# Chunk-scan decays from cumulative logs in stacked wide matmuls, with the surrounding waits rearranged

### Which function is being tuned?

```python
cum = jnp.cumsum(log_a.reshape(b, n, c, h), axis=2).swapaxes(2, 3)
seg = jnp.exp(jnp.where(causal, cum[..., :, None] - cum[..., None, :], -jnp.inf))
scores = jnp.einsum('bnihd,bnjhd->bnhij', q, k) * seg
y_intra = jnp.einsum('bnhij,bnjhe->bnihe', scores, v)
...
q_in = q * jnp.exp(cum).swapaxes(2, 3)[..., None]
y_inter = jnp.einsum('bnihd,bnhde->bnihe', q_in, s_prev)
...
dt = jax.nn.softplus(dt_raw + dt_bias);  log_a = dt * -jnp.exp(a_log)
...
cq, ckv, kr = jnp.split(h @ w_in, ...)          # latent attention
q = (rms_norm(cq, q_norm_w) @ w_uq);  ckv = rms_norm(ckv, kv_norm_w)
k_nope = einsum('bsc,chd->bshd', ckv, w_uk);  v = einsum('bsc,chv->bshv', ckv, w_uv)
```

### What was edited?

The cumulative logs of all four chunks are made once (`cumulative_logs`, 8 matmuls in the middle of a projection), split in a high and a low part, and copied row by row by DMA into `CUR`, where a head's 128 values lie along the free axis. A decay tile is then the sum of row values and negated column values, from stacked operands, in four matmuls of 512 columns, and a mask is added by four more. The row scales are chosen from the same rows by `SEL`. ScalarE's masked logs and GpSimd's widened logs go. The load of the retention decays now waits for the last decay step, as the place is shared. Two weight splits move into the softplus chain of VectorE; half of a rotation and the scaling of the sample state move. In the latent attention the norm sums are made in strips of 32 rows and spread by matmuls after the root, the rotary keys are copied by ScalarE and not by GpSimd, and reads of keys, values and the last two sample turns are shared between VectorE and ScalarE.

```diff
@@ def pe (scan)
-            pe.wait_ge(law_done, c + 1)
-            for h8 in range(8):
-                mm = nc.tensor.matmul(PS[:, b + 2 + h8 // 4, (h8 % 4) * P:(h8 % 4 + 1) * P], LAW[:, h8].rearrange("p g s -> p (g s)"),
-                                      UPTO, start=True, stop=True)
+            pe.wait_ge(cur_loaded, 16 * 2 * NTT)
+            for half in range(2):
+                for g in range(2):
+                    mm = nc.tensor.matmul(PS[:, b + 2 + half, :], SEL[:, c, 64 - 64 * g:192 - 64 * g],
+                                          CUR[0:64, 1024 * g + 512 * half:1024 * g + 512 * half + 512],
+                                          start=g == 0, stop=g == 1)
...
-            pe.wait_ge(l_done, c + 1)
-            for h in range(SH):
-                mm = nc.tensor.matmul(PS[:, b + h // 4, (h % 4) * P:(h % 4 + 1) * P], LM[:, h, :], UPTO,
-                                      start=True, stop=True)
+            for q in range(4):
+                nc.tensor.matmul(PS[:, b + q, :], CUM[:, c, :], CUR[:, q * 512:(q + 1) * 512], start=True, stop=False)
+            for q in range(4):
+                mm = nc.tensor.matmul(PS[:, b + q, :].rearrange("p (h i) -> p h i", h=4), NGH[:],
+                                      IDH[:].unsqueeze(1).broadcast_to([P, 4, P]), start=False, stop=True)
...
+        def cumulative_logs(k):
+            if k != 4:
+                return
+            wait_free(pe, "ssm xT0")
+            pe.wait_ge(dt_done, 1)
+            b = bank0("ssm xT0")
+            for c in range(NTT):
+                for q in (2, 3):
+                    mm = nc.tensor.matmul(PS[32 * q:32 * q + 32, b, c * P:(c + 1) * P],
+                                          LA[:, c:c + 2, :].rearrange("p c h -> p (c h)"), UPTO, start=True, stop=True)
+            mm.then_inc(cum_full, 1)
...
-        hin(1)
+        hin(1, before_k=cumulative_logs)
+        pe.wait_ge(cum_read, 1)
         x_tokens(1)
@@ def act (scan)
+        def choices():
...
+        def cum_highs():
+            act.wait_ge(cum_place_free, 1)
+            act.wait_ge(scv_done, 1)
+            for r in (0, 32):
+                nc.scalar.activation(CUM[r:r + 32], IDENT[r:r + 32, r:r + NTT].unsqueeze(2).broadcast_to([32, NTT, P]), ACT.Copy)
+            act.wait_ge(cum_full, 1)
+            nc.scalar.activation(CUM[64:P].rearrange("p c i -> p (c i)"), PS[64:P, bank0("ssm xT0"), :],
+                                 ACT.Copy).then_inc(cum_high, 1)
...
             if g == 0:
-                masked_logs(0)
+                choices()
...
-            a.splits(2)
-            if c < NTT - 1:
-                masked_logs(c + 1)
-            a.splits(2)
+            a.splits(4)
@@ def dve (scan)
             link(nc.vector.scalar_tensor_tensor(DH[:], DH[:], 1.0 / k, DS2[:], ALU.add, ALU.mult))
+            if k == 11:
+                a.splits(1)
         link(nc.vector.scalar_tensor_tensor(DH[:], DH[:], 1.0, DS_[:], ALU.add, ALU.mult))
+        a.splits(1)
...
-        a.splits(2)
         conv_read(20)
...
+            if g == 1:
+                dve.wait_ge(cum_high, 1)
+                nc.vector.tensor_tensor(CUM[96:P].rearrange("p c i -> p (c i)"), PS[96:P, bank0("ssm xT0"), :],
+                                        CUM[96:P].rearrange("p c i -> p (c i)").bitcast(F32), ALU.subtract).then_inc(cum_read, 1)
             rotate(g)
...
         chunk_scores(0)
         a.splits(2)
+        rotate(3, (0,))
         for c in range(NTT):
...
-            if c % 2 == 0:
-                dve.wait_ge(sss_loaded, 16 * (k + 1))
-                s = SSS[:].rearrange("p b (h d) -> p (b h) d", d=SHD)
-                link(nc.vector.tensor_tensor(s, s, DECB[:, 32 * k:32 * k + 32].unsqueeze(2).broadcast_to([P, 32, SHD]), ALU.mult))
             if c == 0:
-                rotate(3)
+                rotate(3, (1,))
+            if c == 2:
+                state_decay(1)
             rstd_pair(("hin", 4 + c), VTF[:, 2 * c:2 * c + 2, :])
...
             a.splits(2)
+            if c == 0:
+                state_decay(0)
@@ def pool (scan)
+        pool.wait_ge(cum_read, 1)
+        for c in range(NTT):
+            for part in range(2):
+                pool.dma_start(CUR[32 * part + c:32 * part + c + 1, :],
+                               CUM[64 + 32 * part:64 + 32 * part + SH, c, :]).then_inc(cur_loaded, 16)
...
+        wait_full(pool, ("ssm D", 3))
         pool.dma_start(SEG[:], io["ret_decays"]).then_inc(seg_loaded, 16)
@@ latent attention
+                mm = nc.tensor.matmul(PS[32 * q:32 * q + 32, b, 0:TH], ONES[:, 0:32], SQC[:, t, (q % 2) * TH:(q % 2 + 1) * TH],
+                                      start=n == 0, stop=n == (1 if q >= 2 else 3))
...
+        def latent_spread(k):
+            pe.wait_ge(xq_done, k + 1)
+            if k != 2:
+                return
+            pe.wait_ge(lr_done, 1)
+            b = bank0("mla cnorm")
+            for q in range(4):
+                mm = nc.tensor.matmul(PS[:, b + q, 0:TH], ONES[32 * q:32 * q + 1, :], V2[32 * q:32 * q + 1, 1, :],
+                                      start=True, stop=True)
+            mm.then_inc(lspread_full, 1)
...
         step = "smp qlat"
         acquire(pe, step)
-        wait_free(pe, ("uq", 7))
...
+            if hg == 3:
+                wait_free(pe, ("uq", 7))
...
+        def keys_rotary(h0, h1):
+            act.wait_ge(kr_done, 2)
+            nc.scalar.activation(KTT[64:128, h0:h1, :], KRT[64:128, 0:NP_].unsqueeze(1).broadcast_to([64, h1 - h0, NP_]),
+                                 ACT.Copy).then_inc(krr_done, 1)
...
+            if NCK - 2 <= h < NCK:
+                act.wait_ge(turn_full, h + 1)
+                act.wait_ge(pv_full, h)
+                nc.scalar.copy(PTS[:].rearrange("p g k -> p (g k)"), SA[:, 2 * P:4 * P]).then_inc(pts_done, 1)
...
-        nc.vector.reciprocal(V2[:, 0], V2[:, 0]).then_inc(lv_done, 1)
+        nc.vector.reciprocal(V2[:, 0], V2[:, 1]).then_inc(lv_done, 1)
...
-        nc.gpsimd.tensor_copy(KTT[64:128, :, :], KRT[64:128, 0:NP_].unsqueeze(1).broadcast_to([64, MH, NP_])).then_inc(krr_done, 1)
```

More of the change, by code:

```diff
@@ L882, in hyb_parts @@
     REGION, ZONE = e.REGION, e.RSTD_OFF
-    IDENT, ONES, UPTO, AFTER, PV, RSTD = e.IDENT, e.ONES, e.UPTO, e.AFTER, e.PV, e.RSTD
+    IDENT, ONES, UPTO, AFTER, NEGM, PV, RSTD = e.IDENT, e.ONES, e.UPTO, e.AFTER, e.NEGM, e.PV, e.RSTD
     acc, bank0, halves = e.acc, e.bank0, e.halves
@@ L910, in hyb_parts @@
     EM = at("ssm_weights", [P, SH, P], REGION + 66560)
-    LM = at("ssm_masked_log", [P, SH, P], REGION + 74752)
+    CUR = at("ssm_cum_rows", [P, SH * P], REGION + 74752, F32R)
+    CUM = at("ssm_cum", [P, NTT, P], ZONE + 25088, F32R)
     XEND = at("ssm_x_end", [P, 1024], REGION + 82944)
     CS = at("ssm_c_decayed", [P, 8, P], REGION + 87040)
-    LAW = at("ssm_log_wide", [P, 8, 2, 64], REGION + 91136)
+    SEL = at("ssm_row_choice", [64, NTT, 192], REGION + 91136, F32R)
+    IDH = at("identity_high", [P, P], REGION + 94208, F32R)
+    NGH = at("negative_high", [P, P], REGION + 94720, F32R)
     BC = at("ssm_bc", [P, 2, T], REGION + 95232)
@@ L971, in hyb_parts @@
     xr_loaded, cms_done, dskip_done = sem("ssm_rows_loaded"), sem("c_samples_done"), sem("d_skip_done")
-    law_done, l_done, xend_done = sem("log_wide_done"), sem("masked_log_done"), sem("x_end_done")
+    xend_done = sem("x_end_done")
+    cum_full, cum_place_free = sem("ssm_cum_full"), sem("ssm_cum_place_free")
+    cum_high, cum_read, cur_loaded = sem("ssm_cum_high_done"), sem("ssm_cum_read"), sem("ssm_cum_rows_loaded")
     cbe_done, em_done, m_done = sem("c_decay_done"), sem("weights_exp_done"), sem("weights_done")
@@ L1329, in read_qk @@
             ins.then_inc(free(step), 1)
[L1331 to L1336, removed]
+        def choices():
+            eye = lambda r0, r1, c0, n, w: IDENT[r0:r1, c0:c0 + n].unsqueeze(2).broadcast_to([r1 - r0, n, w])
+            for r0, r1, c0 in ((0, 96, 64), (96, P, 96)):
+                nc.scalar.activation(CUR[r0:r1, :].rearrange("p (h i) -> p h i", h=SH), eye(r0, r1, c0, SH, P), ACT.Copy,
+                                     scale=-1.0)
+            for z in (0, P):
+                nc.scalar.activation(SEL[:, :, z:z + 64], eye(0, 64, 64, NTT, 64), ACT.Copy)
+            for r in (0, 32):
+                nc.scalar.activation(SEL[r:r + 32, :, 64:P], eye(r, r + 32, r, NTT, 64), ACT.Copy)
+            nc.scalar.activation(IDH[:], IDENT, ACT.Copy)
+            nc.scalar.activation(NGH[:], NEGM, ACT.Copy)
+        def cum_highs():
+            act.wait_ge(cum_place_free, 1)
+            act.wait_ge(scv_done, 1)
+            for r in (0, 32):
+                nc.scalar.activation(CUM[r:r + 32], IDENT[r:r + 32, r:r + NTT].unsqueeze(2).broadcast_to([32, NTT, P]), ACT.Copy)
+            act.wait_ge(cum_full, 1)
+            nc.scalar.activation(CUM[64:P].rearrange("p c i -> p (c i)"), PS[64:P, bank0("ssm xT0"), :],
+                                 ACT.Copy).then_inc(cum_high, 1)
```

(89 more changed lines are left out.)

### What did one profiled run look like?

The page is one execution under the profiler, slowest core; times in us unless marked ns, Lnnn a source line. Parts: engine busy times, 40 slices in busy tenths (PEclk is TensorE's granted clock), DMA queues, the critical chain, the costliest instruction groups (busy, mean ns, idle before and its releaser), DMA issues.

```text
span 2329.3 us, 49235 instructions
## 1 busy us (share of the span) xinstructions
PE 2285.4 (98%) x19762; PEld 2216.8 (95%) x19762; DVE 1131.7 (49%) x1777; ACT 788.6 (34%) x1396; POOL 179.1 (8%) x240
## 2 busy tenths in 40 slices
PE   9999999998999999999999999999999999999998
PEld 9999999997888999999999999999987789999997
DVE  4444334766545544444334444433657655444433
ACT  4332233553324433223333233233324334222322
POOL 0000001021100010000010000001213511000000
PEclk9999999999999999999999999999999999999999
DMA  4333333232343333333333233333446823333333
GB/s 144 90 90 90 100 100 111 76 101 78 94 145 109 90 91 86 96 90 90 100 100 91 90 91 94 99 100 98 133 168 203 278 92 91 93 96 92 93 102 105
DMA packets 119618, 249.46 MB, mean 107 GB/s; under 512 B 15232, under 2 KB 15376, under 8 KB 118144
## 3 DMA queue, kind: packets, MB, share of 16 engines
q1 hardware_dynamic: 105552, 193.05, 28.1%
q0 software_dynamic: 13792, 54.43, 6.8%
q10 hardware_dynamic: 144, 0.09, 0.0%
HBM read 237.30 MB, written 9.95 MB: 106 GB/s over the span
## 4 chain that ended last, share of the span: by engine, by line
PE 72%; DVE 3%; ACT 0%; issue 0%; DVEq 0%; ACTq 0%
PE psum L355 62%; PE psum L2255 2%; PE psum L2300 1%; PE psum L2292 1%; PE psum L1127 1%; PE psum L2224 1%; DVE w_low L333 1%; PE psum L2198 1%; PE psum L2348 1%; PE psum L2242 0%; PE psum L1051 0%; PE psum L1114 0%; PE psum L1041 0%; DVE keys L2561 0%; PE psum L999 0%
## 5 line engine op out<-in xcount | busy, mean ns | idle before, releaser
L333 DVE TENSOR_TENSOR w_low<-w_raw,w_high 128x512 fp32r<-128x512 f32 x718 | 517.2, 739 | 642.0 <-ACT w_high L327 641.4
L355 PE MATMUL psum<-x_high,w_high 128*128 128x260 f32 x3840 | 774.1, 283 | 8.2 <-DVE w_low L333 5.3
L355 PE MATMUL psum<-x_low,w_high 128*128 128x260 f32 x3840 | 770.7, 282 | 0.0
L355 PE MATMUL psum<-x_high,w_low 128*128 128x260 f32 x3840 | 769.3, 282 | 0.0
L355 PEld LDWEIGHTS psum<-x_high,w_high 128*128 128x128 f32 x3840 | 589.0, 188 | 13.5 <-issue 4.5
L355 PEld LDWEIGHTS psum<-x_low,w_high 128*128 128x128 f32 x3840 | 592.1, 189 | 0.0
L355 PEld LDWEIGHTS psum<-x_high,w_low 128*128 128x128 f32 x3840 | 590.9, 188 | 0.0
L327 ACT ACTIVATE w_high<-w_raw 128x512 fp32r<-128x512 f32 x718 | 433.2, 623 | 450.6 <-PE psum L355 436.2
L355 PE MATMUL psum<-hidden_high,w_low 128*128 128x260 f32 x1408 | 284.0, 283 | 0.0
L355 PE MATMUL psum<-hidden_high,w_high 128*128 128x260 f32 x1408 | 282.9, 282 | 0.0
L355 PE MATMUL psum<-hidden_low,w_high 128*128 128x260 f32 x1408 | 282.9, 282 | 0.0
(11 more groups left out here) (383 smaller groups left out, 1758.9 us busy)
## 6 DMA issues: line engine op xcount, KB each, us to landing
w_raw<-in_weights_dram SPq DMA_DIRECT2D x720, 256.0 KB, 2.7
cache_pages<-in_cache_pages_dram POOLq DMA_DIRECT2D x128, 272.0 KB, 4.2
ret_sample_state<-in_state_ret_dram POOLq DMA_DIRECT2D x2, 2048.0 KB, 8.3
out_ret_s_dram<-ret_sample_state POOLq DMA_DIRECT2D x2, 2048.0 KB, 6.6
out_y_dram<-residual SPq DMA_DIRECT2D x8, 260.0 KB, 2.2
ssm_sample_state<-in_state_ssm_dram POOLq DMA_DIRECT2D x2, 1024.0 KB, 5.4
out_ssm_s_dram<-ssm_sample_state POOLq DMA_DIRECT2D x2, 1024.0 KB, 4.4
residual<-in_x_dram SPq DMA_DIRECT2D x3, 520.0 KB, 6.9
```

The costliest lines, as they stand in the source:

```text
L333: nc.vector.tensor_tensor(WL[:, slot, :], WRAW[:, slot, :], WH[:, slot, :].bitcast(F32), ALU.subtract).then_inc(w_split, 1)
L355: mm = nc.tensor.matmul(PS[:, b0 + 2 * m + half, 0:cols], w, x[:, half * cols:(half + 1) * cols], start=start, stop=stop)
```

### How fast was the old version?

| | |
|---|---|
| median of three runs | 2332.46 us (2331.43 to 2333.15) |
| profiled execution, time / span | 2330.95 us / 2329.3 us |
| mean granted TensorE clock | 0.993 |
| TensorE matmul (PE) busy | 2285.4 us, 98% |
| VectorE (DVE) busy | 1131.7 us, 49% |
| ScalarE (ACT) busy | 788.6 us, 34% |
| GpSimd (POOL) busy | 179.1 us, 8% |
| chain that ended last, share of PE | 72% |

### What happened to the run time?

Change in run time: -0.36%.

| | before | after |
|---|---|---|
| median of seven runs | 2331.43 us (2329.39 to 2333.32) | 2323.62 us (2319.78 to 2325.34) |
| after : before | | 0.9964, 95% interval [0.9954, 0.9975] |
| profiled execution, time / span | 2330.95 / 2329.3 us | 2323.62 / 2321.3 us |
| mean granted TensorE clock | 0.993 | 0.992 |

The kernel became 7.8 us (0.36%) faster. The forecast was 27 us, and the measured time lies above the forecast range.

The account below looks back on a forecast made before the run. The prediction took TensorE, busy 98% of the span, as the bound. Scan matmul time, scan waits and latent attention, net 9 us each, sum to 27 us: 2332.5 - 27 = 2305.5 us, range 2295 to 2317.

Parts of the forecast that it names:

- the new scan decays: Scan, matmul time: shorter row-scale and decay steps, after costs for cumulative logs and a VectorE wait, net 9 us.
- The waits of the scan: Scan: TensorE's idle time at the softplus chain and the sample state, mostly removed, net 9 us.
- the latent attention: Latent attention: norm records, key/value waits, halved reciprocal, removed key copy and last sample turns, net 9 us.
- such waits in two chunks: Scan row-scale steps: TensorE's waits for GpSimd's widened logs in two chunks go, about 3 us.
- The matmul time of a chunk: Scan: wide fp32r matmuls at 0.237 us each bring a quiet chunk from 5.8 to 2.85 us; four save 12.
- VectorE's sample-state addition: Scan: decays of chunks 1 and 3 now wait for this addition, giving back some 4 us.
- The cumulative step: Scan: 8 narrow fp32 matmuls (16 records) for the cumulative logs, a cost of 1.9 us.
- worst case: Scan: late row copies or waits for their reading cost some 30 us with the clock, giving 2335 us; slower 0.02.
- the division: Softplus chain: weight splits inside it remove TensorE's 3.1 us idle, near 4 us with the clock.
- the scaling: Sample state: its moved scaling would mostly shift the wait to the next one; half the rotation earlier removes near 5 us.
- The norm sums in strips: Latent attention: 24 norm records of 5.42 us become strips, saving 3.5 us, less 0.7 for the spread.
- The key/value stretch: Latent attention: TensorE's waits of 3.6 us in this stretch should lose 3.

### Why the prediction failed

**The main cause.** The kernel gained 7.8 us and not 27, mainly because the new scan decays, counted at 9 us, show no worth where they stand. With the decays alone put back the kernel took 2323.5 us, against 2323.62 with them, and TensorE's scan took 210.57 and 210.60 us. Their matmul time is indeed shorter, but it was not what the chunks waited for: more than half of it turned into waits, most of them for VectorE, and the step that feeds them costs more than what was left. The waits of the scan, counted as another 9 us, gave 1.6, and the latent attention, counted at 9 us, gave 4.6.

**A wait was counted that was a low clock.** In the kernel before, the forecast read the 3.71 us of one row-scale step as 1.93 us of matmuls and 1.8 us of waiting for the logs that GpSimd widened, and counted about 3 us of such waits in two chunks as gain. That reading failed. GpSimd's copy for this chunk had ended at 528.7 us, over 14 us earlier, and TensorE was busy without a gap; the granted clock was 0.50. In the next chunk the same sixteen records took half the time at 1.00:

```profile
543.30:546.87 3.57, 3.57 (x18) 3.57 (x17) 2.75 (x2) 0.00 (x0) 0.53 (x1) 0.50 0.49 147
568.41:570.29 1.88, 1.88 (x18) 1.88 (x17) 0.94 (x2) 0.00 (x0) 0.34 (x1) 1.00 0.51 87
```

The other chunk is alike: 3.22 us at 0.56.

**The matmul time of a chunk: the direction was right, the size off.** The forecast took 0.237 us for a matmul of 512 columns and came to 2.85 us for row scales and decays against 5.8 before. In the chunk without a long wait the twelve matmuls took 3.2 us, 0.27 each, and the old ones 5.4. So a quiet chunk saves 2.2 us and not 2.95.

**The time that this frees was taken as gained, and became waits.** The forecast gave 4 of its 15 us back for VectorE's sample-state addition. From the scores of chunk 0 to the end of the scan the new decays save 3.8 us in all (101.92 against 105.69 with the old ones), of the 11 expected. The steps of TensorE take two sets of PSUM banks in turn, and a decay step can start only when the step two before it has been read. In chunk 1 that is the outer product of the samples, read by a VectorE addition of 2.3 us that is itself behind a scaling of 2.3 us. TensorE waited 4.8 us there, in chunk 3 another 2.2, and in chunk 0 it waited 2.1 us for ScalarE's read of a projection and 1.1 us for VectorE. With the old decays the wait in chunk 1 is shorter, since their row-scale step is longer, and ends at the same instruction. With both VectorE instructions cut to an eighth of their columns the kernel took 2315.81 us, 7.8 less: this is the time they hold back, the lower clock behind the waits included.

**Why the sum is nothing.** Against the 3.8 us saved stand the 5.5 us of the step that feeds the decays, and 1.7 us come from elsewhere: at the softplus chain, ahead of both, the kernel with the old decays is longer (64.15 against 62.44 us). There GpSimd's copy of 1.04 us is back, VectorE's last small instruction of the chain takes 0.96 us beside it and 0.28 without it, TensorE waits 2.8 us instead of 2.2, and the granted clock behind the wait is 0.65 instead of 0.77.

**The lower clock was missed as a price of the new waits.** After the idle 4.8 us the first four decay matmuls took 2.07 us, against 1.21 in the chunk that did not wait, and the granted clock of the 14 us around them is 0.76. It is a mix of the two levels, 1.2 and 2.4 GHz: in the projection right behind, pairs of matmuls of 260 columns start 0.43 us apart at first and 0.24 us apart later. The section "What's actually happening" of the Trainium skill's page "TensorE: Matmul & The Clock Gate" names these two levels and says that the throttled one is the default, which activity releases; the trace agrees, as the matmuls behind the wait are the slow ones.

**The cumulative step was counted at 1.9 us and cost 5.5.** Its eight matmuls stand in the middle of a projection and need a bank that VectorE is still reading. TensorE waited 2.9 us there, and the half projection behind it took 7.2 us, where the half ahead of it took 6.0. Placed three blocks later in the same projection, the step cost 1.2 us, TensorE was never idle in the stretch, and the kernel took 2318.95 us, 4.7 less. The forecast put this wait at nothing. Its worst case (2335 us) was about late row copies of the cumulative logs and a wait for their reading, and TensorE waited for neither in the trace.

**The waits of the scan were counted as removed, 9 us, and were mostly moved.** With the old decays and the rest of the change the scan is 1.6 us shorter than before (210.57 against 212.15). At the softplus chain VectorE is busy 11.3 of 13 us with and without the division: two splits moved forward in its order leave the work the same, and TensorE's wait of 3.1 us became one of 2.2 us half a projection later, with the slow matmuls again behind it. Four traces set the division beside GpSimd's copy: the stretch took 63.02 us undivided with the copy and 64.15 divided with it, 61.21 undivided without the copy and 62.44 divided without it. So in these single traces the division made it 1.1 to 1.2 us longer, and what shortened it by 1.7 to 1.8 us was that GpSimd no longer widens logs there. With the chain undivided again, the kernel took 2322.55 us, no slower than divided. At the sample state the wait of 6.3 us did vanish, as forecast, and turned up before the next decays. With the scaling back in its old place the kernel took 2324.58 us and its scan 210.65 us against 210.60: 1.3 us of wait came back at one step and 3.8 us went at the other. The half rotation that was moved was not run alone. The forecast saw that the scaling "mostly moves to the next wait", but put a price of 4 us on it and no price on the clock.

**The latent attention was counted at 9 us and gave 4.6.** The norm sums in strips behaved as forecast: 24 records take 1.95 us where they took 5.42. The Trainium skill's page "TensorEngine Tiling (Array Packing)", section "Theoretical Speedup", allows up to four times for a dimension of 32 or less; the trace shows 2.8 for these strips. The key/value stretch lost 2.3 of its 3.6 us of idle time, where 3 were forecast. The halved reciprocal did not pay: it fell from 3.41 to 1.78 us, but the projection behind it now needs the spread root, which it did not before:

```profile
1662.77 1.29 DVE L333 TENSOR_TENSOR w_low<-w_raw,w_high 128x512 fp32r<-128x512 f32 x2
...
1665.00 1.78 DVE L2601 RECIPROCAL latent_variance<-latent_variance 128x260 f32<-128x260 f32 x1
1666.81 0.42 ACT L2442 ACTIVATE latent_variance<-latent_variance 128x260 f32<-128x260 f32 x1 [6.03 <-DVE latent_variance L2601]
...
1667.37 0.72 PE L2202 MATMUL psum<-latent_variance,constants 1*128 1x260 f32 x8 [2.37 <-ACT latent_variance L2442]
```

These are rows of the timeline of the kernel after. TensorE waits 2.4 us in one place for the root, about what it had waited there before in two (1.2 and 0.9 us). From the first scores to the output projection the attention took 0.7 us less (142.57 against 143.26), but the first block group of that projection ran 13.3 us instead of 11.8, at a lower clock, so that 0.9 us of the gain was lost there in all. Part of the 4.6 us is chance. The other five changed kernels have the same latent attention, with the same 2.4 us of waiting for the root, and took 104.5 to 106.0 us up to the first scores instead of 102.99: behind the root the clock fell in each of their traces and stayed at 1.00 in this one. No run takes these parts of the attention one by one; they are read from the traces.

### What carries over to other kernels?

A share of 98% for TensorE is an average. Before counting shorter matmuls as gain, ask of each step that gets shorter what releases the next one; if that is another engine's fixed order, the saved time turns into a wait, and the wait can be paid again in the clock. A step that takes twice its usual time without a gap is not waiting: look at the granted clock there before counting a wait as gain. A new step that borrows a buffer belongs behind the moment when its reader is done, even if that is a few blocks later: three blocks were worth 4.7 us here. Moving an instruction in the order of an engine that is itself the bound of the stretch moved the wait here, twice, and did not remove it.

### What did the runs show of the hardware that was not expected?

The wide fp32r matmuls started 0.26 to 0.28 us apart in the decay steps, where 0.237 was taken from the matmuls of the values with the same 512 columns. In the kernel after, the output projection of the latent attention began at the lower clock (its first matmuls 0.21 us apart, 0.12 in the kernel before) although the wait just before it was 0.7 us. The traces of the other five changed kernels have the same wait of 0.7 us there, and the matmuls behind it started at the lower clock, or fell to it soon after, in two of them and not in three; what decides it was not tried. The softplus chain shows the same: a wait of 2.8 us without a fall of the clock in the undivided kernel, and one of 2.2 us with it in the divided one. So the same steps differ by 1 to 2 us from trace to trace. And an instruction of VectorE on 8 rows of 128 columns took 0.96 us in the two traces in which GpSimd copied 128x1024 values at the same time, and 0.28 us in the five traces without that copy.
